# Queries of the decay levels written packed to a buffer of their own, in a two-layer hybrid model with a mixture of experts

## The diff under test

The decayed queries no longer share the keys' buffer. They go to a new view QP, [128, 4 heads, 136] for each parity, that holds second halves only, without gaps; it lies in the tile of the values HV, so that the first level waits for the transposes that read HV. The matmul of level v > 0 takes a moving operand of 64 columns for each head and segment (8 in segment 0) in place of 128 (16) and writes the heads next to each other in the bank. The drain reads the bank without gaps and writes the same entries as before. The second halves of the keys' buffers are zeroed once by GpSimd at its start.

```diff
--- before.py
+++ after.py
@@ -298,6 +298,7 @@
         TMP = heads(12)
         X = [level_x[:, i] for i in (0, 1)]
         DD = [DV, LF]
+        QP = [tile(3)[:, i * HEADS * T // 2:(i + 1) * HEADS * T // 2].rearrange("p (h t) -> p h t", h=HEADS) for i in (0, 1)]
         MS_DA, MS_HG = DQ, EF
         OHG = K
         KEND, QB = EF, SG
@@ -578,6 +579,12 @@
 
             return x if v == 0 else x.rearrange("p (n two m) -> p n two m", two=2, m=LEVELS[v])[:, :, 1, :]
 
+        def packed_half(x, m):
+
+            if m <= 8:
+                return x.rearrange("p h (n m) -> p (h n) m", m=m)
+            return x[:, :, META // 2:T // 2].rearrange("p h (n m) -> p h n m", m=m)
+
         def level_blocks(x, m):
 
             if m <= 8:
@@ -857,9 +864,12 @@
                         if n >= 4:
                             pe.wait_ge(lv_drained, n - 3)
                         for h in range(HEADS):
-                            out = banks[LEVEL_BANKS[n % 4]][0:tn, h * P:h * P + tn]
-                            k, q = ((K, Q) if v == 0 else (X[v % 2], X[v % 2]))
-                            ins = pe.matmul(out, k[:, h, t0:t0 + tn], q[:, h, t0:t0 + tn], start=True, stop=True)
+                            if v == 0:
+                                w, k, q = tn, K, Q[:, h, t0:t0 + tn]
+                            else:
+                                w, k, q = tn // 2, X[v % 2], QP[v % 2][:, h, t0 // 2:(t0 + tn) // 2]
+                            out = banks[LEVEL_BANKS[n % 4]][0:tn, h * w:(h + 1) * w]
+                            ins = pe.matmul(out, k[:, h, t0:t0 + tn], q, start=True, stop=True)
                         ins.then_inc(lv_full, 1)
 
                 if l == 0:
@@ -1596,7 +1606,9 @@
                     if v > 2:
 
                         dve.wait_ge(lv_full, lv0 + sum(1 for a, _ in levels if a <= v - 2))
-                    dve.tensor_tensor(level_part(X[v % 2], m, 1), level_part(Q, m, 1), level_part(DD[v % 2], m, 1),
+                    if v == 1:
+                        full(dve, ("vt", l, "hv", 2))
+                    dve.tensor_tensor(packed_half(QP[v % 2], m), level_part(Q, m, 1), level_part(DD[v % 2], m, 1),
                                       ALU.mult).then_inc(xq_ready, 1)
 
                 def level_drain(v):
@@ -1609,12 +1621,14 @@
                         dve.wait_ge(lv_full, n + 1)
                         if n > 0:
                             dve.wait_ge(lv_drained, n)
-                        bank = banks[LEVEL_BANKS[n % 4]][0:tn, :].rearrange("p (h t) -> p h t", h=HEADS)[:, :, 0:tn]
+                        bank = banks[LEVEL_BANKS[n % 4]][0:tn, 0:HEADS * (tn if v == 0 else tn // 2)]
                         m = second_halves(masks[0:tn, v, 0:tn], v).unsqueeze(1)
                         out = ST[g][0:tn, :, :]
-                        if v > 0:
-                            out, bank = (x.rearrange("p h (n two m) -> p h n two m", two=2, m=LEVELS[v])[:, :, :, 1, :]
-                                         for x in (out, bank))
+                        if v == 0:
+                            bank = bank.rearrange("p (h t) -> p h t", h=HEADS)
+                        else:
+                            out = out.rearrange("p h (n two m) -> p h n two m", two=2, m=LEVELS[v])[:, :, :, 1, :]
+                            bank = bank.rearrange("p (h n m) -> p h n m", h=HEADS, m=LEVELS[v])
                         dve.copy_predicated(out, m.to_broadcast(list(out.shape)), bank).then_inc(lv_drained, 1)
 
                 for s in ORDER1:
@@ -1933,6 +1947,8 @@
             link = chain(pool, pool_step)
 
             pool.memset(ZPAD, 0.0).then_inc(pad_ready, 1)
+            for x in X:
+                pool.memset(x, 0.0)
             pool.wait_ge(zero_ready, 1)
             pool.dma_start(slot_rows.ap().rearrange("(p j) w -> p (j w)", p=P), ZERO_ROWS.bitcast(U32)
                            ).then_inc(zero_out, 16)
```

## What the kernel has to compute

```python
scores = jnp.einsum('bhtk,bhsk,bhtsk->bhts', qi, ki, decay)   # decay = exp(b_t - b_s) for s <= t, per channel k
intra = jnp.einsum('bhts,bhsv->bhtv', scores, vi)
...
o_hg = hgrn2_mixer(hq, hf, hv, hg, lb_all[l], hg_norm_w[l], valid)
o_da = diff_attention(dq, dk, dv, lam, lam_init, da_subln_w[l], block_biases)
h = h + (jnp.concatenate([o_hg, o_da], axis=-1) @ w_out[l]).astype(h.dtype)
```

## Baseline

| | |
|---|---|
| median of three runs | 1610.27 us (1609.17 to 1610.63) |
| the profiled execution: its time | 1609.56 us |
| its span in the trace | 1607.7 us |
| TensorE busy (matmul / weight load) | 95% / 82% |
| VectorE, ScalarE, GpSimd busy | 78%, 67%, 8% |
| chain that ended last: TensorE, VectorE, ScalarE | 88%, 5%, 3% |
| L862 (level products) on that chain | 1% |
| granted TensorE clock, mean | 0.98 |

### Its profile

The page is one execution under the profiler, slowest core; times in us unless marked ns, Lnnn a source line. Parts: engine busy times, 40 slices in busy tenths (PEclk is TensorE's granted clock), DMA queues, the critical chain, the costliest instruction groups (busy, mean ns, idle before and its releaser), DMA issues.

```text
span 1607.7 us, 24194 instructions
## 1 busy us (share of the span) xinstructions
PE 1527.4 (95%) x8463; PEld 1322.8 (82%) x8463; DVE 1252.1 (78%) x1455; ACT 1081.7 (67%) x1387; POOL 124.9 (8%) x111
## 2 busy tenths in 40 slices
PE   7999899999999888999999999999999999999993
PEld 6888789999898777887887887887887887887883
DVE  4488655554447756998998999999999999999996
ACT  4466544443447654787787787787787887887884
POOL 0005100000002512001001001001001001002001
PEclk9999999999999988999999999999999999999997
DMA  7531144454343168999999999999999999999961
GB/s 262 179 140 71 56 155 158 157 196 165 138 158 106 53 221 324 386 378 353 382 390 349 393 371 354 394 377 361 393 376 357 390 365 369 391 379 351 396 256 64
DMA packets 193212, 446.66 MB, mean 278 GB/s; under 512 B 7560, under 2 KB 9893, under 8 KB 193141
## 3 DMA queue, kind: packets, MB, share of 16 engines
q1 hardware_dynamic: 187616, 430.01, 72.8%
q0 software_dynamic: 5056, 15.31, 2.7%
q10 hardware_dynamic: 468, 0.40, 0.1%
HBM read 438.98 MB, written 8.81 MB: 279 GB/s over the span
## 4 chain that ended last, share of the span: by engine, by line
PE 88%; DVE 5%; ACT 3%; issue 2%; DMA 1%; POOL 0%; DVEq 0%; SPq 0%; POOLq 0%; ACTq 0%
PE bank L737 80%; PE bank L1062 2%; PE bank L834 1%; PE bank L711 1%; PE bank L862 1%; ACT w_hi L1407 1%; DVE w_lo L1783 1%; DVE w_lo L462 0%; PE bank L726 0%; DVE tiles L1618 0%; PE bank L1001 0%; PE bank L809 0%; ACT tiles L1253 0%; PE bank L926 0%; PE bank L1023 0%
## 5 line engine op out<-in xcount | busy, mean ns | idle before, releaser
L1783 DVE TENSOR_TENSOR w_lo<-ring,w_hi 128x1024 fp32r<-128x1024 f32 x675 | 810.5, 1223 | 85.1 <-ACT w_hi L1407 54.7
L1407 ACT CAST w_hi<-ring 128x1024 fp32r<-128x1024 f32 x675 | 708.7, 1055 | 156.3 <-PE bank L737 155.6
L737 PE MATMUL bank<-w_hi,xg_hi 128*128 128x512 f32 x896 | 355.2, 396 | 4.7 <-DVE w_lo L1783 2.6
L737 PE MATMUL bank<-w_lo,xg_hi 128*128 128x512 f32 x896 | 349.5, 390 | 0.0
L737 PE MATMUL bank<-w_hi,xg_lo 128*128 128x512 f32 x896 | 349.1, 390 | 0.0
L462 DVE TENSOR_TENSOR w_lo<-ring,w_hi 128x1024 fp32r<-128x1024 f32 x138 | 175.4, 1273 | 143.7 <-ACT w_hi L455 143.6
L737 PE MATMUL bank<-x_hi,w_hi 128*128 128x272 f32 x864 | 258.4, 299 | 11.8 <-DVE x_lo L1506 5.8
L737 PE MATMUL bank<-x_hi,w_lo 128*128 128x272 f32 x864 | 253.3, 293 | 0.0
L737 PE MATMUL bank<-x_lo,w_hi 128*128 128x272 f32 x864 | 252.2, 292 | 0.0
L737 PEld LDWEIGHTS bank<-w_hi,xg_hi 128*128 128x128 f32 x896 | 168.2, 188 | 44.0 <-DVE w_lo L1783 9.1
L737 PEld LDWEIGHTS bank<-w_lo,xg_hi 128*128 128x128 f32 x896 | 168.1, 188 | 35.9
(11 more groups left out here) (267 smaller groups left out, 1366.4 us busy)
## 6 DMA issues: line engine op xcount, KB each, us to landing
ring<-in_moe_w_dram SPq DMA_DIRECT2D x338, 1024.0 KB, 7.4
ring<-in_w_in_dram SPq DMA_DIRECT2D x14, 2048.0 KB, 8.0
ring<-in_dense_w_dram SPq DMA_DIRECT2D x14, 2048.0 KB, 7.8
ring<-in_w_out_dram SPq DMA_DIRECT2D x4, 2048.0 KB, 9.1
y_rows<-expert_y POOLq DMA_DIRECT2D x16, 256.0 KB, 2.9
ring<-in_dense_w_dram SPq DMA_DIRECT2D x2, 1536.0 KB, 7.0
ring<-in_dense_w_dram SPq DMA_DIRECT2D x2, 1024.0 KB, 5.2
y_rows<-tiles POOLq DMA_DIRECT2D x3, 512.0 KB, 9.5
```

Source lines behind the costliest of these rows:

```text
L737: i = pe.matmul(out, *((w, x) if w_first else (x, w)), start=start and k == 0 and p == 0, stop=stop and k == len(pairs) - 1 and p == 2)
L1407: act.copy(WH[:, (len(UNITS) + m) % NW, :], src).then_inc(hi_ready, 1)
L1783: dve.tensor_tensor(WL[:, i, :], src, WH[:, i, :].bitcast(F32), ALU.subtract).then_inc(lo_ready, 1)
```

## A guess before measuring

The prediction took f32 weight loads to hold TensorE's level products at 112 ns each, leaving only shorter last streams ahead of eight drains to gain: 8 x 0.05 = 0.4 us. Thus 1610.3 - 0.4 = 1609.9 us, range 1605.5 to 1611.5.

## Timing with the edit

Change in run time: +0.38%.

The changed kernel takes 1616.72 us (median of 6; 1614.86 to 1618.51) against 1610.1 us for the kernel before in the same session. The ratio is 1.0038, 95% interval 1.0026 to 1.0049: slower by 6.6 us between the medians (6 us by the ratio), where 1609.9 us and a time within 0.2% of before had been forecast.

What follows compares the result with a forecast made beforehand.

Steps and rivals of the forecast that it cites:

- the weight loads set the pace of the level products: Levels 1 to 7: unchanged loads of 128 columns were claimed to hold each instruction at 112 ns despite halved moving columns.
- The strongest counter-case: Level stage: moving columns hold the pace, about 96 wide instructions save 53 ns each, 5.1 us; faster by over 0.2%, chance 0.2.
- VectorE and GpSimd add nothing to the time: Level stage: 0.72 us query multiplies and 0.44 us drains stay; two memsets of about 1 us and the wait delay nothing.
- so the halved stream is worth nothing: Levels 1 to 7: cutting moving columns from 128 to 64 was claimed to save nothing per instruction.
- The sum, 1610.3 - 0.4 us: Whole kernel: a shorter last stream, some 50 ns for each of eight waiting drains, saves 0.4 us, giving 1609.9 us.

## Afterwards

### Why the prediction was wrong

**Right: the weight loads set the pace of the level products.** The prediction took from the trace that a load of 128 columns in f32 lets one instruction start every 111 ns, whatever the matmul behind it moves. At the full clock a level moving 64 columns took 2.22 us for 24 instructions, and one moving 128 took 2.28 us. The Trainium skill, page TensorE: Matmul & The Clock Gate, section LDWEIGHTS (loading the stationary operand), has the load's time in ns go with the columns loaded over 1.2. By that an estimate for 128 columns is 107 ns; the 111 ns of the trace at the full clock come near it. The strongest counter-case, that the moving columns set the pace and each instruction saves 53 ns, 1605.2 us in all, did not come. (No row shows 53 ns, and 1605.2 us lies just outside the prediction's own range, which began at 1605.5. Nor does dividing a level block of 24 instructions give 112 ns, for 8 of them load only 16 columns, and these eight loads take 0.26 us together. The pace of 111 ns rests on four loads of the output products, of 0.187 us each, that span 0.52 us.)

**Right: VectorE and GpSimd add nothing to the time.** The query multiply took 717 ns after and 721 before, and each of the two new memsets 1.0 us on GpSimd, in its first 4 us. The new wait and the memsets cost nothing that shows: with both kept, and 128 columns moved again, the kernel took as long as before (ratio 1.0003, interval 0.9994 to 1.0012).

**Wrong: the step from "the loads set the pace" to "so the halved stream is worth nothing".** It held the pace of 111 ns for a constant. The pace goes with the clock, and the clock fell. The sum, 1610.3 - 0.4 us, had no term for the clock, and none of the prediction's rivals had the clock change; a time slower by over 0.2% had a chance of 0.1. The main cause of the measured loss is that TensorE, given 64 moving columns for each load in place of 128, was granted 0.50 of its clock from 165 to 182 us in layer 0 and from 554 to 575 us in layer 1, where the kernel before had 1.00 in the whole of the first stretch and 0.50 only at 560 to 567 us in the second. At that level the loads start 213 ns apart. With the moving columns halved, the scores put next to each other in the bank and nothing else changed, the kernel took 1615.7 us (ratio 1.0038, interval 1.0024 to 1.0052). With the whole change kept and the 64 columns sent twice, it took 1609.97 us (ratio 1.0003). With 64 columns in levels 1 and 2 alone nothing was lost (ratio 1.0004), with 64 in levels 3 to 7 alone the loss was there (1.0054).

The two profiled executions show where the time goes, 3.5 us in the stage of layer 0 and 3.3 us in that of layer 1:

- layer 0, from the first level product to the first output product: 32.5 us before, 34.0 us after, +1.5 us. Part of the slower products falls into time in which TensorE had been waiting: before, it was idle for 2.15 us ahead of the last level; after, levels 5 to 7 follow each other without idle time.
- layer 0, the output products: 4.8 us before, 8.3 us after, +3.5 us. The change doesn't touch them; they inherit the low clock.
- layer 0, from there to the sum of squares: 31.3 us before, 29.8 us after, -1.5 us. The kernel before had its own dip there (0.83 in 180 to 190 us, with 0.50 at 185 to 188 us), and the changed one had not.
- layer 1, levels: 33.8 us before, 37.2 us after, +3.4 us. The output products behind them gain nothing and lose nothing (6.0 and 5.9 us), for the kernel before ran most of them at half clock too.

Both ends of a stage thus depend on where a dip of the clock falls, and a part of the loss was given back. Outside these stages the two profiled executions differ as well: the changed one comes 1.3 us later to its first level, takes 0.4 us less between the two stages and 2.7 us less behind the output projection of layer 1, which leaves 5.0 us between the spans. The kernel that sends the columns twice has the same code up to the first level and was 1.3 us earlier there than the kernel before, so that difference is not laid to the change. Of the 2.7 us, some 2.4 lie in the 32 router products of the next paragraph: they take 6.8 us at half clock before and 4.5 us after, where the clock was full at their start. The kernel before with its moving columns halved had 6.8 us there too, so these 2.4 us are not laid to the columns either.

**The warning could be read in the trace of before.** Later in layer 1 stand 32 router products that move 8 columns for each load of 128. The clock had fallen at 598 us, after TensorE had been idle for 2.61 us. The router's stretches in the kernel before (stretch, length, PE, PEld, DVE, ACT and POOL busy with their instructions, granted clock, DMA share, GB/s; all in us but the last three):

```profile
602.00:604.00 2.00, 2.00 (x12) 2.00 (x11) 0.98 (x5) 0.59 (x1) 0.00 (x0) 0.50 1.03 420
604.00:606.00 2.00, 2.00 (x11) 2.00 (x11) 0.00 (x0) 0.00 (x0) 0.00 (x0) 0.50 1.02 410
606.00:608.00 2.00, 2.00 (x11) 2.00 (x11) 0.00 (x0) 0.00 (x0) 0.00 (x0) 0.50 1.04 399
```

TensorE's matmuls and loads both count as busy all the time, and the clock stays at 0.50. In the changed kernel the same products begin at the full clock, at 609.3 us, and it falls to half under them at 612.1 us, with no idle time from their start to the fall:

```profile
610.00:612.00 2.00, 2.00 (x20) 2.00 (x20) 0.71 (x5) 0.17 (x1) 0.00 (x0) 1.00 1.02 418
612.00:614.00 2.00, 1.81 (x10) 1.71 (x9) 0.09 (x1) 0.00 (x0) 0.00 (x0) 0.52 1.02 406
```

The profile calls the engine busy under this stream of loads, and the clock was not held up all the same. The Trainium skill, page TensorE: Matmul & The Clock Gate, section What's actually happening, says that the default state is the throttled one and that activity releases it; the trace agrees on the two levels, 0.50 and 1.00. The busy share of the profile does not tell which of them is granted: in the changed kernel it was 9.47 of 10 us at 170 to 180 us with the clock at 0.50, and 7.07 of 10 us before with the clock at 1.00. (In part that is the slow clock itself, at which the same work keeps the engine busy for longer.)

Moving 128 columns is no guarantee. The kernel before lost its clock in layer 1 as well, at 560.1 us, under its last level, 1.3 us after TensorE had been idle for 2.14 us. In the kernel with 64 columns in levels 1 and 2 alone it fell at 550.9 us, under level products with 128 columns and 1.1 us after an idle time of 1.99 us, and was back at 1.00 under the same products at 554.3 us. What the change did is to bring that fall forward, from 32 us behind the layer's first level to 21 us, to make the time at half clock three times as long (20.5 us against 6.8), and to add a stretch of 17 us of half clock in layer 0.

What stays open: which signal the chip takes for activity. These runs tell only that moving 64 more columns, useful or not, with the same loads and the same number of instructions, brings back the clock of the kernel before. The layout of the scores in the bank changed together with the columns in every kernel; the router products, which move 8 columns in a kernel without the change, speak for the columns. Whether another number of columns would do was not tried.

### What to carry to other kernels

Where f32 weight loads of 128 columns set TensorE's pace, cutting the moving columns from 128 to 64 saves nothing (2.22 against 2.28 us for 24 instructions) and can cost the clock for that stage and for the matmuls behind it (1610.1 to 1616.7 us here). Before shortening a moving operand, look in the windows of the trace for a place that already moves few columns for each load, and read its granted clock. If the shorter form is wanted for other reasons, sending the columns twice cost nothing here (ratio 1.0003).

### What the runs showed of the hardware that was not expected

- The granted clock went from 1.00 to 0.50 under a stream of loads with 8 moving columns (the router products) with no idle time since the stream's start 2.7 us earlier, and under one with 64 moving columns (the levels of layer 0) with no more than 0.38 us of idle time in the 5 us ahead. With 128 it stayed at 1.00 in the levels of layer 0, although TensorE idled for 2.15 us ahead of the last one; in layer 1 it fell under the last one with 128 columns too.
- At the half clock the f32 loads of 128 columns start 213 ns apart, at the full clock 111 ns: the load's pace goes with the granted clock.
- Reading the moving operand with a stride out of the shared buffer, 64 of 128 columns, took no longer than reading it packed: a level between the projections took 2.22 us for 24 instructions either way.
